# A two-layer convolution and attention trunk: x loaded first, hT modulated in place, the gate moved from the weights to the output tiles

### What is the reference?

```python
def ada_modulation(c, w, b):
    mod = jax.nn.silu(c) @ w + b
    shift, scale, gate = jnp.split(mod, 3, axis=-1)
    return shift[:, None, :], scale[:, None, :], gate[:, None, :]

def conformer_conv_mixer(h, w_in, conv_w, conv_b, ln_g, ln_b, w_out):
    val, glu_gate, z = jnp.split(h @ w_in, 3, axis=-1)
    u = val * jax.nn.sigmoid(glu_gate)
    u = causal_depthwise_conv(u, conv_w) + conv_b        # width 31
    u = jax.nn.silu(layer_norm(u, ln_g, ln_b))
    return (u * jax.nn.silu(z)) @ w_out

for layer in range(2):        # 0: the convolution mixer, 1: dilated attention
    shift, scale, gate = ada_modulation(c, ada_w[layer], ada_b[layer])
    h = rms_norm(x, norm_g[layer]) * (1.0 + scale) + shift
    x = x + gate * mixer(h)
```

### What was edited?

x is loaded without waiting for ada_w; the eight first ada_w loads are issued after the second and third group of x is normalised. The transposes are copied unmodulated into `hT`, and once shift and scale are known `hT` is scaled in place, even blocks on ScalarE and odd ones on VectorE. All 16 `later` pieces come after the convolution, from step 2 of the pipeline on. The output weights are loaded as bf16 straight to their place, without the gate, and each output tile is multiplied by the gate before it is added to x, in both layers. In the pipeline `gate_product` now stands between the two operations of `normalised`. The way back of the convolution's rows to `cTb` is issued by ScalarE instead of SP.

```diff
         for tt in range(NT):
-            if tt in (4, 8):
-                e.wait_ge(ada_in[tt // 4 - 1], 64)
             e.dma_start(out=xs[:, tt, :], in_=x_c[rem(tt)]).then_inc(xy_moved[tt], 16)
...
-            if co >= 0 and j == 3:
-                for k in range(4):
-                    e.wait_ge(c_out[k], 16 * (co + 1))
-                e.dma_start(out=cTb[:, co, :].rearrange("p (q i) -> p q i", q=16), ...
-            if n == 14:
-                e.wait_ge(sem["later_mm"], 4)
-                for kc in range(2):
-                    e.dma_start(out=stg0[kc], in_=wo0_d[kc * 128:(kc + 1) * 128, :]).then_inc(wo0_in[kc], 16)
...
# TensorE
-        modulation()
-        transposes(0, 0, xn0[0])
+        for tg in range(4):
+            transposes(0, tg, xn0[tg % 2])
+        for part in range(2):
+            modulation(part)
...
-                e.wait_ge(sem["hT_dve"], 8 * r + 8)
+                e.wait_ge(sem["hT_act"], 4 * r + 4)
+                e.wait_ge(sem["hT_dve"], 4 * r + 4)
...
-            take(pb, "x_add", n + 1)
+            take(pb, "og", n + 1)
...
-                if n < 3:
-                    transposes(0, n + 1, xn0[(n + 1) % 2])
...
-            if n in LATER_AT:
-                later(LATER_AT[n], 4 + (n - CONV_LAG + 1) % 2)
...
-            if 4 <= n - LATER_Z + 4 < len(LATER):
-                later(n - LATER_Z + 4, 6 + (n - LATER_Z) % 2)
+            if 0 <= n - LATER_Z < len(LATER):
+                later(n - LATER_Z, 6 + n % 2)
# LATER_Z was 7 and is 2
...
# ScalarE
+        def hT_scale(tg):
+            if tg == 0:
+                e.wait_ge(sem["modA"], 1)
+            for c in range(0, 8, 2):
+                dst = hT[:, c, tg * 512:(tg + 1) * 512]
+                e.wait_ge(sem["hT_raw"], 8 * tg + c + 1)
+                e.activation(out=dst, in_=dst, func=AF.Identity,
+                             scale=modA[:, 0, c:c + 1], bias=modT[:, 0, c:c + 1]).then_inc(sem["hT_act"], 1)
+        def rows_back(cc):
+            for j in range(4):
+                e.wait_ge(c_out[j], 16 * (cc + 1))
+            e.dma_start(out=cTb[:, cc, :].rearrange("p (q i) -> p q i", q=16), ...
+        hT_scale(0)
         for n in range(32 + CONV_LAG):
+            if n < 3:
+                hT_scale(n + 1)
...
+                if m >= 6 and m % 4 == 2:
+                    rows_back(m // 4 - 1)
+        rows_back(7)
...
# VectorE
-                e.tensor_scalar(out=hT[:, c, tg * 512:(tg + 1) * 512], in0=bankb[4 + c % 4][:, 0:512],
-                                scalar1=modA[:, 0, c:c + 1], scalar2=modT[:, 0, c:c + 1],
+                e.tensor_copy(out=hT[:, c, tg * 512:(tg + 1) * 512], in_=bankb[4 + c % 4][:, 0:512]
+                              ).then_inc(sem["hT_raw"], 1)
+        def hT_scale(tg):
+            for c in range(1, 8, 2):
+                dst = hT[:, c, tg * 512:(tg + 1) * 512]
+                e.wait_ge(sem["hT_raw"], 8 * tg + c + 1)
+                e.tensor_scalar(out=dst, in0=dst, scalar1=modA[:, 0, c:c + 1], scalar2=modT[:, 0, c:c + 1],
                                 op0=ALU.mult, op1=ALU.add).then_inc(sem["hT_dve"], 1)
...
-        for kc in (0, 2):
-            e.wait_ge(wo0_in[kc], 16)
-            if kc == 0:
-                e.wait_ge(sem["gate"], 4)
-            e.tensor_tensor(out=wog0[:, kc, :], in0=stg0[kc], in1=gate_rep[:, 0, :], op=ALU.mult)...
...
+        def gated_out(n):
+            half = n % 2
+            e.wait_ge(sem["out_mm"], n + 1)
+            if n == 0:
+                e.wait_ge(sem["gate"], 4)
+            else:
+                e.wait_ge(sem["x_add"], n)
+            e.tensor_tensor(out=og0[:, :], in0=banks[4 + n % 2][:, :],
+                            in1=gate_rep[:, 0, half * 512:(half + 1) * 512], op=ALU.mult).then_inc(sem["og"], 1)
         for n in range(TAIL):
+            m = n - OUT_LAG
             if n < 32:
                 normalised(n)
             if 1 <= n < 33:
                 gate_product(n - 1)
-            if 0 <= n - OUT_LAG < 32:
-                residual(n - OUT_LAG)
+            if n < 32:
+                normalised_sum(n)
+            if 0 <= m < 32:
+                gated_out(m)
+                residual(m)
...
# VectorE, layer 1: the same gate product before each residual add, one tile ahead
+                e.tensor_tensor(out=og1[n % 2][:, :], in0=banks[4 + n % 4][:, :],
+                                in1=gate_rep[:, 1, half * 512:(half + 1) * 512], op=ALU.mult).then_inc(sem["og"], 1)
...
# GpSimd
         for tg in range(4):
             norm_scale(0, tg, xn0[tg % 2])
-            if tg == 1:
-                load_w(1)
-        load_later(0)
-        load_later(1)
+            if 1 <= tg < 3:
+                load_ada(tg - 1)
+        load_w(1)
         for cc in range(8):
             tap_matrix(2 * cc + 1)
-            if cc in (1, 2):
-                load_later(cc + 1)
+            if cc >= 6:
+                load_later(cc - 6)
...
-        for kc in (1, 3, 4, 5, 6, 7):
-            e.wait_ge(wo0_in[kc % 4], 16 * (kc // 4 + 1))
-            e.tensor_tensor(out=wog0[:, kc, :], in0=stg0[kc % 4], in1=gate_rep[:, 0, :], op=ALU.mult)...
+        e.wait_ge(sem["u"], 32)
+        e.wait_ge(st_in[0], 32)
+        for kc in range(8):
+            if kc == 4:
+                load_later(2)
+                load_later(3)
+            e.dma_start(out=wo0s[:, kc, :], in_=wo0_d[kc * 128:(kc + 1) * 128, :]).then_inc(sem["wo0_in"], 16)
```

More of the change, by code:

```diff
@@ L28 @@
     "mod_mm", "modT", "modA", "later_mm", "gate",
-    "ss", "std", "rstd_x", "xn_pool", "xn_dve", "hT_tr", "hT_act", "hT_dve",
+    "ss", "std", "rstd_x", "xn_pool", "xn_dve", "hT_tr", "hT_raw", "hT_act", "hT_dve",
     "ag_mm", "sig", "u", "taps_pool", "taps_dve", "conv_mm", "c", "c_moved", "csq", "s1_mm", "s2_mm", "s1", "s2",
     "mu", "mu2", "var", "lnvar", "rstd_c", "nmr",
-    "z0_mm", "sz0", "cn", "cnm", "sn", "uz", "wog_pool", "wog_dve", "out_mm", "x_add",
+    "z0_mm", "sz0", "cn", "cnm", "sn", "uz", "wo0_in", "out_mm", "og", "x_add",
     "v_ones", "item_mm", "sq", "nrm_mm", "ln_q", "rstd_q", "qk", "vt", "turn_mm", "v",
-    "sz1", "s_mm", "pexp", "pmask", "pv_mm", "ln_den", "rden", "onum", "uT",
+    "sz1", "s_mm", "pexp", "pmask", "pv_mm", "ln_den", "rden", "onum", "uT", "wo1_in",
     "end_l0",
@@ L91 @@
 LATER = [(0, 2, j) for j in range(4)] + [(1, part, j) for part in range(3) for j in range(4)]
-LATER_AT = {2 * k + 6: k for k in range(4)}
-LATER_Z = 7
+LATER_Z = 2
 GATES_BEFORE = [0]
@@ L165, in build @@
     w0z_in = [nc.alloc_semaphore(f"w0z_in{i}") for i in range(8)]
-    wo0_in = [nc.alloc_semaphore(f"wo0_in{i}") for i in range(4)]
-    wo1_in = [nc.alloc_semaphore(f"wo1_in{i}") for i in range(2)]
     u_moved = [nc.alloc_semaphore(f"u_moved{i}") for i in range(4)]
@@ L256, in build @@
     ar.reset(mark0)
-    stg0_all = ar.alloc([2, D], F32)
-    stg0 = [ar.t[:, top // 4:top // 4 + D], ar.t[:, top // 4 + D:top // 4 + 2 * D], stg0_all[:, 0, :], stg0_all[:, 1, :]]
-    xn1 = stg0_all.bitcast(BF16).rearrange("p a (b c) -> p (a b) c", c=D)
+    xn1 = ar.alloc([4, D], BF16)
     sqx = ar.alloc([D], BF16)
@@ L262, in build @@
     S2 = ar.alloc([S], F32)
-    t1 = [ar.alloc([512], F32) for _ in range(2)]
+    t1 = ar.alloc([512], F32)
+    og0 = ar.alloc([512], F32)
     t2 = [ar.alloc([512], F32) for _ in range(2)]
@@ L266, in build @@
     szt = [ar.alloc([512], BF16) for _ in range(4)]
-    wog0 = ar.alloc([8, D], BF16)
+    wo0s = ar.alloc([8, D], BF16)
     ar.reset()
@@ L287, in build @@
     VT = ar.alloc([S], BF16)
-    wog1 = [w1sl[i].rearrange("p a b -> p (a b)") for i in (0, 1, 2, 3, 4, 5, 6, 7)]
-    stg1 = [q0[0].bitcast(F32), k0.bitcast(F32)]
+    wo1s = [w1sl[i].rearrange("p a b -> p (a b)") for i in (0, 1, 2, 3, 4, 5, 6, 7)]
+    og1 = [ot, rd]
     def sp_program(e):
@@ L322, in sp_program @@
                             in_=u_d[cc, 4 * r:4 * r + 4].rearrange("q (a g) i -> (q a) g i", a=8)).then_inc(u_moved[r], 16)
-            if co >= 0 and j == 3:
-                for k in range(4):
-                    e.wait_ge(c_out[k], 16 * (co + 1))
-                e.dma_start(out=cTb[:, co, :].rearrange("p (q i) -> p q i", q=16),
-                            in_=c_d[co].rearrange("(q a) g i -> (a g) q i", a=8)).then_inc(sem["c_moved"], 16)
-            if n == 14:
-                e.wait_ge(sem["later_mm"], 4)
-                for kc in range(2):
-                    e.dma_start(out=stg0[kc], in_=wo0_d[kc * 128:(kc + 1) * 128, :]).then_inc(wo0_in[kc], 16)
         e.wait_ge(sem["rstd_c"], 1)
@@ L341, in sp_program @@
                             in_=st_d[k:k + 1, r * 512:(r + 1) * 512].broadcast_to([128, 512])).then_inc(st_in[r], 16)
[L343 to L350, removed]
         for hp in range(7):
@@ L355, in sp_program @@
                 e.dma_start(out=uT_d[hp][:, r * 512:(r + 1) * 512], in_=uT[:, r * 512:(r + 1) * 512]).then_inc(uT_out[r], 16)
[L357 to L361, removed]
         e.wait_ge(sem["item_mm"], 8 * NI)
```

(125 more changed lines are left out.)

### What did one profiled run look like?

How to read it: one execution, slowest core, us unless ns; L and a number is a source line. 1 busy time by engine, 2 the same in 40 slices (tenths; PEclk the granted TensorE clock), 3 DMA queues, 4 the chain that set the end, 5 groups by cost and what they waited for, 6 DMA issues and landing times.

```text
span 1364.4 us, 27215 instructions; the slowest of 8 cores (1346.2 to 1364.4 us)
## 1 busy us (share of the span) xinstructions
PE 1149.9 (84%) x8866; PEld 674.5 (49%) x9024; DVE 776.0 (57%) x1272; ACT 823.4 (60%) x1340; POOL 184.6 (14%) x190
## 2 busy tenths in 40 slices
PE   0578779728987699999998999999999999998788
PEld 0335445404443246556556556556556556556444
DVE  1345546456764245665665666656656756757633
ACT  2331122304488667877877877877877877787500
POOL 2232323240311200000000000000000000004100
PEclk9989899968998799999999999999999999999789
DMA  9946766564700310220220220220221221203323
GB/s 177 251 99 134 154 146 140 123 185 81 120 1 0 59 30 11 48 51 10 47 52 10 47 51 13 44 51 16 42 51 17 40 51 17 40 9 109 124 93 154
DMA packets 73445, 98.97 MB, mean 73 GB/s; under 512 B 38336, under 2 KB 47328, under 8 KB 73312
## 3 DMA queue, kind: packets, MB, share of 16 engines
q0 software_dynamic: 19728, 44.67, 20.1%
q1 hardware_dynamic: 53584, 52.57, 13.1%
HBM read 121.42 MB, written 20.46 MB: 104 GB/s over the span
## 4 chain that ended last, share of the span: by engine, by line
PE 62%; DMA 12%; ACT 11%; issue 9%; DVE 4%; SPq 1%; POOL 1%; ACTq 0%; DVEq 0%; POOLq 0%
PE bank L574 27%; DMA conv_in<-arena 7%; PE bank L561 6%; PE bank L602 5%; PE bank L651 4%; PE bank L541 4%; PE bank L625 4%; DMA arena<-ada_w 4%; PE bank L449 3%; PE bank L487 3%; PE bank L501 2%; PE bank L620 2%; ACT arena L758 2%; ACT arena L768 2%; ACT hT L685 1%
## 5 line engine op out<-in xcount | busy, mean ns | idle before, releaser
L574 PE MATMUL bank<-hT,arena 128*128 128x512 bf16 x1946 | 486.9, 382 | 5.5 <-ACT hT L685 0.8
L574 PEld LDWEIGHTS bank<-hT,arena 128*128 128x128 bf16 x2048 | 200.6, 100 | 184.5 <-issue 4.3
L789 ACT ACTIVATE arena<-bank 128x512 bf16<-128x512 f32 (+1 forms) x320 | 179.6, 561 | 31.0 <-PE bank L602 30.7
L758 ACT ACTIVATE arena<-bank,epsb 128x512 f32<-128x512 f32 x192 | 131.9, 687 | 109.8 <-PE bank L541 105.0
L1038 DVE SCALAR_TENSOR_TENSOR arena<-bank,gq,arena 128x512 bf16<-128x512 f32 x96 | 84.8, 883 | 159.9 <-ACT arena L761 159.9
L561 PE MATMUL bank<-arena,hT 128*128 128x128 bf16 x2048 | 135.2, 219 | 6.1 <-issue 5.5
L602 PE MATMUL bank<-arena 128*128 128x256 bf16 (+1 forms) x768 | 119.4, 251 | 22.2 <-ACT arena L789 22.0
L761 ACT ACTIVATE arena<-arena 128x512 f32<-128x512 f32 x192 | 121.1, 631 | 18.1 <-ACT arena L758 0.7
L449 PE MATMUL bank<-hT,arena 128*128 128x512 bf16 x503 | 123.4, 401 | 7.2 <-DVE hT L884 6.2
L561 PEld LDWEIGHTS bank<-arena,hT 128*128 128x128 bf16 x2048 | 125.2, 106 | 8.0
L768 ACT ACTIVATE arena<-bank 128x512 bf16<-128x512 f32 x192 | 112.8, 588 | 22.0 <-PE bank L574 20.6
(11 more groups left out here) (98 smaller groups left out, 1418.0 us busy)
## 6 DMA issues: line engine op xcount, KB each, us to landing
arena<-w POOLq DMA_DIRECT2D x80, 256.0 KB, 4.5
arena<-ada_w POOLq DMA_DIRECT2D x24, 512.0 KB, 6.4
xs<-x SPq DMA_DIRECT2D x16, 512.0 KB, 13.3
arena<-wo SPq DMA_DIRECT2D x16, 512.0 KB, 4.3
y<-xs SPq DMA_DIRECT2D x16, 512.0 KB, 2.6
arena<-w POOLq DMA_DIRECT2D x8, 512.0 KB, 6.5
conv_in<-arena SPq DMA_DIRECT2D x32, 128.0 KB, 4.5
arena<-conv_in SPq DMA_DIRECT2D x32, 128.0 KB, 2.7
```

The source lines that it names most:

```text
L574: mm = e.matmul(banks[b][:, :], lhsT=w[:, dc, :], rhs=hT[:, dc, r * 512:(r + 1) * 512], start=(dc == 0), stop=(dc == 7))
L758: e.activation(out=sdt[n % 2][:, :], in_=banks[4][:, :], func=AF.Ln, scale=1.0 / 64, bias=epsb[:, 0:1]).then_inc(sem["ln_q"], 1)
L789: e.activation(out=dst, in_=banks[5][:, 0:tot], func=AF.Exp).then_inc(sem["pexp"], 1)
```

### How fast was the old version?

| | |
|---|---|
| median of 3 runs | 1375.12 us (1370.56 to 1459.48) |
| the profiled execution | 1366.09 us, span of its slowest core (core 4) 1364.4 us |
| spans of the 8 cores | 1346.2 to 1364.4 us |
| TensorE matmul busy | 1149.9 us (84%) |
| ScalarE busy | 823.4 us (60%) |
| VectorE busy | 776.0 us (57%) |
| GpSimd busy | 184.6 us (14%) |
| chain that ended last | PE 62%, DMA 12%, ACT 11%, issue 9%, DVE 4% |
| TensorE busy in 0 to 50 us, 50 to 100, 250 to 300, 400 to 450 | 7.13, 35.78, 19.97, 32.42 us |

### What was predicted before the run?

DMA bounds the kernel at the start (busy 96% of the first 50 us), TensorE the pipeline, whose new loop then exceeds TensorE's share. Terms -13 -10 -8.5 +3 +12 -1 give about -18 us: 1357 us, range 1335 to 1378 us.

### Faster or slower?

The edit cost 0.7% of the run time.

The changed kernel took 1378.66 us (median of 13 runs, 1374.34 to 1383.96) against 1370.71 us (median of 13 runs) for the kernel before on the same chips. Three of those 13, at 1433 to 1466 us, ran in a slower state of the chip and are left out of the ratio. The ratio is 1.007, with a 95% interval of 1.0053 to 1.0088: a little slower, by some 8 us. The 1357 us forecast did not come.

The account below looks back on a forecast made before the run.

Parts of the forecast that it names:

- the head: Start to fourth projection tile: x and eight ada_w tiles land first, four tiles end near 84 us, not 97.4; 13 us gained.
- the bound: Before the first tile: x (8.4 MB) and eight ada_w tiles (4.2 MB) land at 194 GB/s, at most 65 us.
- The convolution: Four gate pieces leave it, with their ada_w wait (6.78 us) and matmuls; row transfers leave SP queue; 10 us gained.
- The way to the normalisation: Before the normalisation: the 8.52 us output weights wait goes; ScalarE's wait for the last rows costs back about 3 us.
- The steady pipeline: Layer 0 pipeline: gate pass of about 0.69 us makes the loop exceed TensorE's share; 0.5 us in 23 steps, 12 us lost.
- Layer 1: End of layer 1: two passes fit beside an output tile, about 1 us added; GpSimd's weight products go, about 2 us gained.
- the way to slower: Pipeline waits on 16 later loads, weights, full VectorE: 1.5 us over 32 steps, no first-tile gain; 1390 us; over 2% slower: 0.07.

### Why was the prediction wrong?

The main cause of the slower kernel is the product with the gate that VectorE now makes on each layer 0 output tile. Taking only that product out of the changed kernel brought it from 1378.7 to 1362.3 us; putting only that product (with the single buffer that goes with it) into the kernel before brought that from 1370.5 to 1380.8 us. It costs not because VectorE is full but because of where it stands: VectorE works strictly through its list, and in each step it stood waiting for the output tile that TensorE was computing in the same step, 24.4 us in 95, before it could go on to the normalisation on which the next z tile hangs. It had waited as long before the change (23.2 us in 82), but each pass behind that wait lengthens the round through TensorE, VectorE and ScalarE. With all passes kept and the output tile merely taken a step later, the wait fell to 1.3 us, the steady pipeline from 94.4 to 80.3 us and the time to 1361.9 us. (The Trainium skill, "PSUM — Partial Sum Buffer", section "Engine vs sequencer instructions", says that the queues of ScalarE and VectorE are strictly first in, first out; this run agrees, since the place in the list alone decided 14.1 us of the steady pipeline.)

The forecast had most of that loss, 12 us. It gave 18 us faster, where 8 us slower were measured, for two other reasons: it counted 13 us of gain at the head that was not there, and it had no term for the start and the end of the pipeline, which lost 15 us.

Point by point, with the medians of the eight cores' traces:

- **The head, forecast as 13 us gained: wrong.** The step that failed is "about 69 us, and four tiles of some 3.6 us then end near 84 us", compared with 97.4 us. Four things were off. The row at 97.4 us belongs to the fifth tile and not to the fourth, which was 3.5 us earlier. ada_w landed at 69.6 us and not at 65: the bound took 12.6 MB at 194 GB/s, but by then some 15 MB had moved (219 GB/s in the first 25 us, 257 in the next 25, then 169 and 167), the first projection weights and the taps among them. The matmuls of the modulation and ScalarE's in-place scaling (0.80 us a block, four blocks before the first tile) took 5.9 us and not 4, so the first tile began at 75.5 us. And the first two tiles took 5.5 us each, the next two 3.4. The first ran mostly at the lower clock, after 25 us in which TensorE had been busy 7.27 us; behind the second TensorE waited 2 us for the next blocks to be scaled. The kernel before had shown such a tile too; its first took 5.4 us on the chain (`51.03 5.40 PE bank L449 x15`). The fifth tile began at 93.1 us, against 90.3 before: 3 us lost instead of 13 gained. (In the trace of the kernel before with only the gate product added it began at 84.1 us, so the loss may be as much as 9 us.)
- **The convolution, forecast as 10 us gained: right.** From the fifth to the last projection tile the time fell by 12.5 us (10 to 15 over all traces of the two fronts). No run separated the causes, but the traces of the kernel before point to one: on each core TensorE waited once for the ada_w of a gate piece, 7.2 to 8.4 us, and the matmuls of the four pieces took 5.0 us, 12.6 us together. That moving the row transfers from the SP queue helped does not show: TensorE waited 9.3 us for the convolution's input before and 10.7 us after, in the median of the cores.
- **The way to the normalisation, forecast as 8.5 - 3 = 5.5 us gained: right in size.** 4.8 us were gained. The wait of 8.52 us for the output weights went and ScalarE waited 3.8 us for the last rows, as forecast; but 6.75 us of waiting for the rows of statistics came to stand on the chain where the weights had been, and what made up for it stays open.
- **The steady pipeline, forecast as 0.5 us in each of 23 steps, 12 us: right in mechanism, and in size partly by luck.** The 21 steps between output tile 0 and 21 took 11.9 us more. Without the gate product 8.0 of them came back, and without it and the new order all of them (82.2 us, 82.5 before). So the gate product costs 8.0 / 21 = 0.38 us a step, about half of a pass of 0.69 us, in a round that makes two steps. The rest is the new order, which puts the SiLU gate product ahead of the second normalisation pass and lengthens the same round, by 3.3 to 4.2 us in all; the forecast had no term for it.
- **The start and the end of the pipeline: missing from the sum.** The forecast counted the extra pass only where the pipeline is steady. At the end, where output tile, gate, add, row statistics, scaling and transposes follow one another, the pass cost another 8.0 us, for the last 11 tiles 0.73 us each, so all of it. The start took 7.9 us more. With 14 of the 16 later loads of ada_w left out it took 32.6 instead of 43.2 us, so the loads cost it; that they cost more than before because they begin at step 2 instead of 7, beside the loads of the output weights, is argued and not shown. I had named the waits for later loads only in the way to slower, and given them no term in the sum.
- **Layer 1, forecast as 1 us gained: right.** 2.7 us were gained ahead of its output tiles and 1.2 us lost in them, where two passes of VectorE do fit beside a tile. What gave the 2.7 us was not tested.

The sum of the stretches is +2.8 - 12.5 - 4.8 + 7.9 + 11.9 + 6.9 - 2.7 + 1.2 = +10.7 us, close to the 11.3 us by which the median core's span grew (1355.7 to 1367.0 us) and the 8 us of the timed runs. Of the 28 us between the 17.5 us that the terms of the forecast gain and these 10.7 us lost, 16 are the head and 15 the start and end of the pipeline; the rest of the terms were off by under 3 us together. The rest of the change is worth having: with the gate product left out, and with it kept but taken a step later, the kernel is faster than before, by 0.4% and 0.6%.

### What carries over to other kernels?

In a software pipeline over several in-order engines, do not ask only whether the engine that gets a new pass has time left; follow the round of waits. If an engine stands in its turn waiting for a result of the same step, each pass behind that wait may be paid in part in every step (here 0.38 us of 0.69), and taking the result one step later can remove the wait without removing work. Count a new pass also where the pipeline drains, since there little overlaps it (here it was paid in full). When a row of a chain is the base of a forecast, check which tile it belongs to. And work moved out of a loaded stage (here the loads of ada_w) arrives in another: look at what DMA carries there before counting it as gone.

### What was not expected of the hardware?

In the first 50 us TensorE was busy 10.71 us at a granted clock of 0.99; from 50 to 75 us it stood at 0.50 throughout, and from 75 to 87 us at 0.79 on the mean. That cost the first tile about 2 us (5.4 us, against 3.4 for the fourth), and not more than in the kernel before, whose first tile took as long. ScalarE's in-place scaling of a bf16 block of 512 columns in SBUF took 0.80 us, VectorE's 0.41 us for the same block. Loads of ada_w pieces of 512 KB landed in 5.0 to 11.0 us, the slowest (10.97 us) beside the loads of the output weights.
